# The compression bias as two-column products of high and low parts, placed behind the first group of compression products

## The chip, the cores and the metric

The kernel runs on one core of one Trainium2 chip. The metric is the device time of one execution in microseconds. The engines work side by side, each through its own queue: TensorE (PE for its products, PEld for the weight loads that go before them), VectorE (DVE), ScalarE (ACT), GpSimd (POOL) and SyncE (SP, which here only issues transfers). They wait for each other through semaphores. TensorE's clock is granted at one of two levels, 1.2 or 2.4 GHz.

## What is computed

The kernel is one inference step of one decoder layer: an FFN, a mixer (a short convolution beside a sparse attention), a second FFN, a final norm. There are 512 prompt rows and 8 sample rows. What the change touches is the compression of each sample's 2048 cached rows into 127 summaries, for keys (k) and for values (v):

```python
def compress(rows, w1, w2, pe):
    chunks = rows[...].reshape(b_, n_chunks, CMP_STRIDE, KV_HEADS, HEAD_DIM)
    part = jnp.einsum('bcsgd,rsdh->bcrgh', chunks, w1)
    hid = jnp.einsum('rsd,rsdh->h', pe.reshape(CMP_RATIO, CMP_STRIDE, HEAD_DIM), w1)
    for r in range(CMP_RATIO):
        hid = hid + part[:, r:r + n_cmp, r]
    return jax.nn.silu(hid) @ w2

kc = compress(rows_cmp[:, :, 0], w_cmpk1, w_cmpk2, pe_cmpk)
vc = compress(rows_cmp[:, :, 1], w_cmpv1, w_cmpv2, pe_cmpv)
```

The second line of `hid` is the bias: 128 values for k and 128 for v, the same for every sample. Each is a sum over 2 x 16 x 64 = 2048 products of position code `pe` and weight `w1`.

## The kernel before, in words

Precision of FP32 is kept in two ways. Some products take plain FP32 operands (F32); TensorE runs each as two records. Most take operands that are split in a high part and a low part (type F32R, `fp32r` in the profile): high x high, high x low, low x high are three products, one record each.

The program begins with the compression. SyncE loads the small tables, then `w1` for k and for v (1 MB each), `w2`, and the FFN's inputs. GpSimd gathers the cached rows of a sample into `XC` (two buffers, 2 MB each). For one sample TensorE turns the rows (`turn_rows(n)`, four 128x128 turns each, n = 0 to 3 the k rows and 4 to 7 the v rows of the first sample, 8 to 11 the k rows of the second), ScalarE writes the high part of what was turned (`rows_hi`, tiles XT0h for k and XT1h for v), VectorE the low part (`rows_lo`, XT0l and XT1l), and `first(kk, b)` multiplies them with `w1h` and `w1l`: 48 products of 254 columns. ScalarE adds the bias and takes SILU (`hidden`), `second` multiplies with `w2`. The rows' banks are used again, so the turn of row n waits until VectorE has done row n - 4 (`xt_lo`).

`w1` itself is split too: ScalarE writes `w1h` (`split_w1(0)` for k and `split_w1(1)` for v), GpSimd writes `w1l` behind it.

The order on each engine is written by hand. TensorE: the turns of small tables (`per` holds the position codes, turned into columns that ScalarE copies to `pet`), `hidden_bias(0)`, the turns of rows 0 to 3, `first(0, 0)` with the turns of rows 4 to 11 in it, `hidden_bias(1)`, and then a loop over the samples. ScalarE: the small copies, `split_w1(0)`, `rows_hi(0)`, `split_w1(1)`, `rows_hi(4)`, `rows_hi(8)`, the copy of the bias to `hpe`, `hidden(0, 0)`, the loop. VectorE: `rows_lo(0)`, `rows_lo(4)`, `rows_lo(8)`, the loop. SyncE's queue holds the first FFN loads behind `hpe_done`.

`hidden_bias(k)` is 16 FP32 products of one column: weights `w1[:, k, j, :]` (128 x 128), moving operand one column of `pet`, summed in one column of bank 6.

Behind the compression come FFN, mixer, attention and FFN, all with TensorE as the engine that is busy nearly throughout.

Of the kernel before, what the change touches and what calls it, by code (L numbers as in the profile page):

```python
# [19 lines left out]
F32 = mybir.dt.float32  # L20
F32R = mybir.dt.float32r
I32 = mybir.dt.int32
U32 = mybir.dt.uint32
ALU = mybir.AluOpType
ACT = mybir.ActivationFunctionType
AX = mybir.AxisListType

P = 128
# [92 lines left out]
def build(nc, a):  # L121

    with ExitStack() as ctx:
        base = 16512

        def at(name, off, shape, dt=F32):
            return nc.alloc_sbuf_tensor_at(name, shape, dt, offset=base + off)

        def sem(name):
            return ctx.enter_context(nc.semaphore(name))  # L130
# [3 lines left out]
        X0, W0, T0 = 0, 3 * DC * CHB, 3 * DC * CHB + 2 * 12288 + 2 * 24576  # L134
# [13 lines left out]
        def small(name, shape, dt=F32):  # L148
            n = int(np.prod(shape[1:])) * 4
            t = at(name, o[0], shape, dt)  # L150
            o[0] += (n + 31) // 32 * 32
            return t
# [14 lines left out]
        hpe = small("hpe", [P, 2])  # L167
# [51 lines left out]
        w1 = at("w1", W0, [P, 2, 16, P])  # L219
        w1h = at("w1h", W0 + 57344, [P, 2, 16, P], F32R)  # L220
        w1l = at("w1l", A0 + 16384, [P, 2, 16, P], F32R)
# [1 line left out]
        xrs = at("xrs", T0, [DB, D])  # L223
        SH = [at(f"SH{k}", T0 + 4096 + 2048 * k, [P, KVH, NCMP]) for k in range(2)]
        per = at("per", T0 + 8192, [16, 2, P])
        pet = at("pet", T0 + 9216, [P, 2, 16])
        scr = at("scr", T0 + 10240, [DB, 2 * DCV])
        gnr = at("gnr", T0 + 14336, [44, P])
        ptf = at("ptf", T0 + 14848, [DB, P])
# [37 lines left out]
        bank = ctx.enter_context(nc.psum_tensor("bank", [P, 8, 512], F32))  # L267

        def acc(g):

            return bank[:, 2 * (g % WS):2 * (g % WS) + 2, 0:HT]
# [7 lines left out]
        def halves(xt, n):  # L279


            m = n % 4
            half, s = slice(HD * (m % 2), HD * (m % 2) + HD), m // 2 * 4
            for g in range(KVH):
                yield xt[half, s:s + 4, :, g], bank[HD * g:HD * (g + 1), m, :].rearrange("p (s c) -> p s c", s=4)
# [13 lines left out]
            sem, ("xsq_step", "x_sums", "x_mean_ready", "x_root_ready", "x_diag_ready"))  # L299
        w1_loaded = [sem("w1k_loaded"), sem("w1v_loaded")]  # L300
        hid_done, hid_act, cmp_done, cmp_ev = map(sem, ("hid_done", "hid_act", "cmp_done", "cmp_emptied"))
        pe_tp, pe_ev, hpe_done, hpe_ready = map(sem, ("pe_turned", "pe_emptied", "hpe_done", "hpe_ready"))
        hi_done, lo_done, grp_done, acc_free = map(sem, ("hi_done", "lo_done", "grp_done", "acc_free"))
        xh_done, xl_done, x_step, ssq_ready, std_ready, r_ready = map(
            sem, ("xh_done", "xl_done", "x_step", "ssq_ready", "std_ready", "r_ready"))
# [3 lines left out]
        sc_ready = sem("sc_ready")  # L309
# [315 lines left out]
        def _(act):  # L625
# [30 lines left out]
            act.dma_start(gnr[4 * DC:4 * DC + 12, :], a["conv_w"][0].rearrange("k (c p) -> (k c) p", p=P)).then_inc(gnr_loaded, 16)  # L656

            act.wait_ge(pe_tp, 1)
            act.activation(pet[:, :, :].rearrange("p k j -> p (k j)"), bank[:, 4, 0:32], ACT.Copy).then_inc(pe_ev, 1)
            act.activation(sc[:, :, :, :].rearrange("p c k b -> p k c b"),  # L660
                           bank[:, 4, 64:128].rearrange("p (k c b) -> p k c b", k=2, c=4), ACT.Copy).then_inc(sc_ready, 1)
            act.activation(gn4[:, :, :].rearrange("p k c -> p (k c)"), bank[:, 4, 128:160], ACT.Copy).then_inc(sc_ready, 1)
# [24 lines left out]
            def rows_hi(n, i=0):  # L687

                for n in range(n, n + 4):
                    act.wait_ge(xt_tp, i * 16 + (n + 1))  # L690
                    for dst, src in halves(XTH[n // 4 % 2][n // 8 % 2], n):
                        ins = act.activation(dst, src, ACT.Copy)  # L692
                    ins.then_inc(xt_hi, 1)
# [8 lines left out]
            split_w1(1)  # L702
            rows_hi(4)
            rows_hi(8)
            act.wait_ge(hpe_done, 1)
            act.activation(hpe[:, :], bank[:, 6, 0:2], ACT.Copy).then_inc(hpe_ready, 1)
            act.wait_ge(hpe_ready, 1)
            hidden(0, 0)
            with act.Fori(0, DB // 2 - 1) as i:
# [59 lines left out]
            for t in range(23):  # L769
                if U_M1 + t + 4 < U_M3:  # L770
                    hi(U_M1 + t + 4)
                if 8 <= t < 12:
                    c = t - 8
# [28 lines left out]
            for kk in range(2):  # L802
                act.wait_ge(tp_done, TBC + kk + 1)
                for r in range(2):
                    for g in range(KVH):
                        src = bank[HD * g:HD * (g + 1), 6 + kk, :].rearrange("p (s r c) -> p s r c", r=2, c=PCH)[:, :, r, :]
                        ins = act.activation(xtp[kk][HD * r:HD * (r + 1), :, g, :], src, ACT.Copy)
# [111 lines left out]
            for t in range(QT + 1):  # L919
                p = P if t < QT else DB  # L920
# [6 lines left out]
        def _(dve):  # L927
            tt, ts, stt = dve.tensor_tensor, dve.tensor_scalar, dve.scalar_tensor_tensor
# [6 lines left out]
            def rows_lo(n, i=0):  # L935

                for n in range(n, n + 4):
                    dve.wait_ge(xt_hi, i * 16 + (n + 1))
                    pair = n // 4 % 2, n // 8 % 2
                    for (dst, src), (hi_, _) in zip(halves(XTL[pair[0]][pair[1]], n), halves(XTH[pair[0]][pair[1]], n)):  # L940
                        ins = tt(dst, src, hi_.bitcast(F32), ALU.subtract)  # L941
                    ins.then_inc(xt_lo, 1)

            def compressed(kk, b, i=0):

                dve.wait_ge(cmp_done, i * 4 + (2 * b + kk + 1))
                dst, src = ((kcS, bank[:, 6, 0:NCMP]), (vcS, bank[0:NCMP, 7, 0:P]))[kk]
                dve.tensor_copy(dst[:, bass.ds(i * 2 + b, 1), :].rearrange("p o c -> p (o c)"), src).then_inc(cmp_ev, 1)


            rows_lo(0)
            rows_lo(4)
            rows_lo(8)
            with dve.Fori(0, DB // 2 - 1) as i:
                for b in range(2):
                    rows_lo(8 * b + 12, i)
                    compressed(0, b, i)
                    rows_lo(8 * b + 16, i)
                    compressed(1, b, i)
# [165 lines left out]
            for g in range(KVH):  # L1125
                ins = dve.tensor_copy(qp[HD * g:HD * (g + 1), :, HPG * g:HPG * (g + 1)],
                                      Q[HD * g:HD * (g + 1), :, SEQ:T].rearrange("p j b -> p b j"))
# [243 lines left out]
        def _(pe):  # L1371
            def turn(dst, src):

                n = src.shape[0]
                return pe.transpose(dst, src, ident[0:n, 0:n])  # L1375
# [12 lines left out]

            def hidden_bias(k):

                pe.wait_ge(w1_loaded[k], 16)
                for j in range(16):
                    ins = pe.matmul(bank[:, 6, k:k + 1], w1[:, k, j, :], pet[:, k, j:j + 1], start=(j == 0), stop=(j == 15))  # L1393
                return ins

            def turn_rows(n, i=0):
# [58 lines left out]
                if rows is not None and not every:  # L1455
                    turn_rows(rows + 3, i)

            pe.wait_ge(pe_ev, 1)
            hidden_bias(0)
            for n in range(4):  # L1460
                turn_rows(n)
            pe.wait_ge(sc_ready, 3)
            pe.wait_ge(w1_lo, 1)
            first(0, 0, rows=4, every=True)
            hidden_bias(1).then_inc(hpe_done, 1)
            pe.wait_ge(w2_loaded, 32)
            pe.wait_ge(w1_lo, 2)
            with pe.Fori(0, DB // 2 - 1) as i:
                for b in range(2):
                    first(1, b, i, 8 * b + 12, (0, b))  # L1470
                    first(0, b + 1, i, 8 * b + 16, (1, b))
# [61 lines left out]
            for h in range(2):  # L1533
                ins = pe.matmul(acc(G_ST[0])[:, h, :], ones[:, :], rdg[:, h * HT:(h + 1) * HT], start=True, stop=True)
# [26 lines left out]
            for c in range(4):  # L1561
                ins = turn(bank[0:10, 2, c * P:(c + 1) * P], tail[:, c, :])
# [11 lines left out]
            for b in range(DB):  # L1574
                ins = pe.matmul(bank[0:64, 5, P:P + 1], qpf[:, 64 * b:64 * b + 64], kv[:, 4, SEQ + b:SEQ + b + 1], start=(b == 0), stop=(b == DB - 1))
# [4 lines left out]
            for k in range(5):  # L1580
                ins = pe.matmul(bank[0:64, k, :], zz[:, :], zr[:, :], start=True, stop=False)
# [41 lines left out]
            for kk in range(2):  # L1623
                pe.wait_ge(tp_ev, TBC - 1 + kk)
                for s in range(CH):
                    ins = turn(bank[:, 6 + kk, s * PCH:(s + 1) * PCH], xcp[:, s, kk * P:(kk + 1) * P])
                ins.then_inc(tp_done, 1)
            for kk in range(2):
# [4 lines left out]
                for r in range(2):  # L1633
                    for s in range(8):
                        ins = pe.matmul(bank[:, 5 + kk, 0:KVH * PCMP].rearrange("p (g c) -> p g c", g=KVH), w1p[kk][:, 8 * r + s, :],  # L1635
                                        xtp[kk][:, s, :, r:r + PCMP], start=(r + s == 0), stop=(r == 1 and s == 7))
                ins.then_inc(cph_done, 1)
            pe.wait_ge(cph_act, 1)
            for g in range(KVH):
                ins = pe.matmul(bank[HD * g:HD * (g + 1), 7, 0:PCMP], w2[:, 0, :], shp[0][:, g * PCMP:(g + 1) * PCMP], start=True, stop=True)  # L1640
            ins.then_inc(cpo_done, 1)
            pe.wait_ge(cph_act, 2)
            for g in range(KVH):
                ins = pe.matmul(bank[0:PCMP, 5, P + g * HD:P + (g + 1) * HD], shp[1][:, g * PCMP:(g + 1) * PCMP], w2[:, 1, :], start=True, stop=True)
# [98 lines left out]
            for n, m in enumerate((8, 8, 5)):  # L1743
                for s in range(8 * n, 8 * n + m):
                    c = s * P if s < 16 else PAST + 1 + (s - 16) * P
                    w = P if s < 20 else NCMP
                    ins = turn(bank[0:w, (5, 4, 6)[n], (s - 8 * n) * 64:(s - 8 * n + 1) * 64], ps[:, c:c + w])
# [41 lines left out]
            for t in range(QT + 1):  # L1789
                p = P if t < QT else DB  # L1790
                ins = pe.matmul(bank[0:p, 2, t:t + 1], ssq[:, t * P:t * P + p], ones[:, 0:1], start=True, stop=True)
# [67 lines left out]
```

## Time and profile before

| | us |
|---|---|
| median of 3 runs | 1533.72 (1532.19 to 1534.24) |
| profiled execution | 1533.38 |
| its span in the trace | 1531.6 |
| TensorE busy | 1490.4 (97%) |
| VectorE, ScalarE, GpSimd busy | 617.1, 526.3, 519.2 |

The profile is of one execution. The page gives each engine's busy time, the span in 40 slices with the granted clock of TensorE, and the chain of work that ended last: followed back from the last instruction, at each step to what released it. An instruction group is written as line, engine, operation, tile written <- tiles read. The views used below are the page, the waits, the timeline, the groups of one line, the issues of transfers, and busy times by stretch.

### The profile page before, as it was taken

The numbers are of one execution on the slowest core, as the hardware profiler recorded it, in microseconds if no ns is written. First come the engines' busy times: TensorE is split into PE (matmuls) and PEld (weight loads), VectorE is DVE, ScalarE is ACT, GpSimd is POOL, SyncE is SP. The second block draws the span as 40 slices with busy tenths as digits, with TensorE's granted clock in tenths as the row PEclk, the third lists the DMA queues.
The fourth block names the chain that finished last, engine by engine and source line by source line (L and its number), as shares of the span: only waits on it lengthen the run. The fifth ranks groups of instructions, "written<-read, shape, count | busy, mean of one in ns | idle before, by whom it ended". The sixth has DMA issues, their size and how long they took to land.

```text
span 1531.6 us, 27708 instructions
## 1 busy us (share of the span) xinstructions
PE 1490.4 (97%) x11562; PEld 1387.2 (91%) x11562; DVE 617.1 (40%) x990; ACT 526.3 (34%) x801; POOL 519.2 (34%) x251
## 2 busy tenths in 40 slices
PE   7999999999999999999899998999899999999998
PEld 7999999999999999983376666999899999999997
DVE  4676323410334744942045553221583332023263
ACT  5667422311323221223344443432334432122221
POOL 4330444543444433410000001544444444344440
PEclk9999999999999999999979999999999999999999
DMA  8430232322224423247833331332322232222321
GB/s 299 170 129 36 83 99 93 123 71 81 83 93 138 154 83 100 67 149 281 298 133 131 135 112 42 98 109 82 106 87 84 89 130 93 73 83 82 96 69 56
DMA packets 118668, 173.10 MB, mean 113 GB/s; under 512 B 4823, under 2 KB 112059, under 8 KB 115445
## 3 DMA queue, kind: packets, MB, share of 16 engines
q1 hardware_dynamic: 114924, 121.89, 25.0%
q0 software_dynamic: 3456, 50.33, 8.2%
q8 instruction: 41, 0.67, 0.2%
q14 instruction: 15, 0.12, 0.0%
q10 hardware_dynamic: 232, 0.09, 0.0%
HBM read 168.55 MB, written 7.95 MB: 115 GB/s over the span
## 4 chain that ended last, share of the span: by engine, by line
PE 95%; DMA 2%; ACT 1%; DVE 1%; issue 1%; SPq 0%; ACTq 0%; DVEq 0%
PE bank L1499 71%; PE bank L1441 6%; PE bank L1375 5%; PE bank L1695 2%; PE bank L1663 2%; PE bank L1708 2%; PE bank L1607 2%; DMA GB<-cache_sel_kv,idx 1%; PE bank L1635 1%; PE bank L1393 1%; PE bank L1655 1%; PE bank L1691 1%; PE bank L1710 0%; ACT ptp L836 0%; DMA w<-w_cmpk 0%
## 5 line engine op out<-in xcount | busy, mean ns | idle before, releaser
L531 POOL TENSOR_TENSOR wlo<-raw,whi 128x1024 fp32r<-128x1024 f32 (+3 forms) x183 | 461.0, 2520 | 682.6 <-ACT whi L650 682.2
L650 ACT ACTIVATE whi<-raw 128x1024 fp32r<-128x1024 f32 (+3 forms) x183 | 196.5, 1075 | 672.6 <-PE bank L1499 662.6
L1499 PE MATMUL bank<-xh,whi 128*128 128x260 f32 (+1 forms) x2032 | 409.9, 283 | 1.6 <-issue 1.1
L1499 PE MATMUL bank<-xh,wlo 128*128 128x260 f32 (+1 forms) x2032 | 409.4, 283 | 0.0
L1499 PE MATMUL bank<-xl,whi 128*128 128x260 f32 (+1 forms) x2032 | 408.7, 283 | 0.0
L1499 PEld LDWEIGHTS bank<-xh,whi 128*128 128x128 f32 (+1 forms) x2032 | 312.6, 188 | 3.6 <-issue 2.2
L1499 PEld LDWEIGHTS bank<-xh,wlo 128*128 128x128 f32 (+1 forms) x2032 | 312.4, 188 | 0.3
L1499 PEld LDWEIGHTS bank<-xl,whi 128*128 128x128 f32 (+1 forms) x2032 | 311.5, 188 | 0.3
L1031 DVE TENSOR_TENSOR tmp<-bank,rr 128x520 f32<-128x520 f32 x88 | 61.6, 700 | 284.0 <-PE bank L1499 283.6
L1499 PE MATMUL bank<-hl,whi 128*128 128x260 f32 x704 | 142.1, 283 | 0.0
L1499 PE MATMUL bank<-hh,wlo 128*128 128x260 f32 x704 | 141.5, 282 | 0.0
L1499 PE MATMUL bank<-hh,whi 128*128 128x260 f32 x704 | 141.2, 282 | 0.0
L1499 PEld LDWEIGHTS bank<-hh,wlo 128*128 128x128 f32 x704 | 108.5, 188 | 0.0
L1499 PEld LDWEIGHTS bank<-hh,whi 128*128 128x128 f32 x704 | 108.4, 188 | 0.0
L1499 PEld LDWEIGHTS bank<-hl,whi 128*128 128x128 f32 x704 | 108.3, 188 | 0.0
L1038 DVE TENSOR_TENSOR hl<-tmp,hh 128x520 f32 x44 | 90.8, 2064 | 40.2 <-ACT hh L751 40.2
L522 POOL DMA_INDIRECT GB<-cache_sel_kv,idx x16 | 15.0, 940 | 223.6 <-PE bank L1711 129.4
L1045 DVE SCALAR_TENSOR_TENSOR xT<-bank,xT 128x520 f32<-128x520 f32 x32 | 22.4, 700 | 161.0 <-PE bank L1499 161.0
L941 DVE TENSOR_TENSOR XT0l<-bank,XT0h 64x512 fp32r<-64x512 f32 x64 | 44.1, 690 | 27.3 <-ACT XT0h L692 25.8
L972 DVE TENSOR_TENSOR tmp<-tmp,tmp 128x520 f32<-128x520 f32 x21 | 53.4, 2545 | 0.7
L941 DVE TENSOR_TENSOR XT1l<-bank,XT1h 64x512 fp32r<-64x512 f32 x64 | 44.1, 689 | 21.3 <-ACT XT1h L692 20.7
L850 ACT ACTIVATE sm<-sm,nmx 128x128 f32<-128x128 f32 (+1 forms) x64 | 35.1, 550 | 42.7 <-DVE nmx L1246 42.6
(295 smaller groups left out, 1885.5 us busy)
## 6 DMA issues: line engine op xcount, KB each, us to landing
raw<-ffn_w_gate SPq DMA_DIRECT2D x22, 1024.0 KB, 5.3
raw<-ffn_w_up SPq DMA_DIRECT2D x22, 1024.0 KB, 5.3
raw<-w_mix_in SPq DMA_DIRECT2D x17, 1024.0 KB, 5.1
raw<-ffn_w_down SPq DMA_DIRECT2D x8, 1536.0 KB, 6.5
raw<-ffn_w_down SPq DMA_DIRECT2D x8, 1280.0 KB, 5.8
wt<-win_kv_sample SPq DMA_DIRECT2D x16, 512.0 KB, 3.9
raw<-w_mix_out SPq DMA_DIRECT2D x4, 1024.0 KB, 4.9
win_kv_sample<-state_win_kv SPq DMA_DIRECT2D x1, 4088.0 KB
```

The lines of the kernel that those rows point to most:

```text
L531: pool.tensor_tensor(tile(wlo, w, k, u), raw_tile(u), tile(whi, w, k, u).bitcast(F32), ALU.subtract)\
L650: act.activation(dst, src, ACT.Copy).then_inc(hi_done, 1)
L850: act.activation(v, v, ACT.Exp, bias=nmx[:, n % 2, q:q + 1], scale=SCALE, accum_out=lsm[:, n % 2, q:q + 1]).then_inc(big_exp, 1)
L941: ins = tt(dst, src, hi_.bitcast(F32), ALU.subtract)
L972: ins = tt(ssq[:, :], ssq[:, :], tmp[6][:, :], ALU.add)
L1031: tt(two(dst[:, :]), acc(g), two(rr[:, :]), ALU.mult).then_inc(acc_free, 1)
L1038: tt(hl[:, c, :].rearrange("p o t -> p (o t)"), tmp[1 + j][:, :], hh[:, c, :].rearrange("p o t -> p (o t)").bitcast(F32), ALU.subtract).th ...
L1375: return pe.transpose(dst, src, ident[0:n, 0:n])
L1441: ins = pe.matmul(hid, w[:, kk, j, :], x[kk][b % 2][:, s, r:r + NCMP, :].rearrange("p c g -> p (c g)"), start=(s + r + n == 0), stop=(s == ...
L1499: ins = pe.matmul(acc(g)[0:m, h, :], w[:, u % WS, c, 0:m], x[:, c, h * HT:(h + 1) * HT], start=(c == 0 and n == 0), stop=(c == k - 1 and n ...
L1607: pe.matmul(bank[0:64, q % 5, :], qps[q // 5][:, :], kt[q % 2][:, :], start=False, stop=False, skip_group_check=True).then_inc(kt_used, 1)
L1663: pe.matmul(bank[:, q, 0:(q + 1) * P], qz[:, g, q * P:(q + 1) * P], k[:, 0:(q + 1) * P], start=True, stop=True)\
```

## The change

The bias products take the split weights. `pet` gets a second column for each `j`: column 0 is the position code rounded to F32R (written by ScalarE as before), column 1 what is left of it (written by VectorE, a new subtraction). For each `j` there are two products of two columns, one with `w1h` and one with `w1l`, into two columns of bank 6. VectorE adds the two columns into `hpe`; ScalarE's copy is gone. Both biases now stand behind `first(0, 0)`; before, the first stood ahead of the first turned rows.

```diff
-        pet = at("pet", T0 + 9216, [P, 2, 16])
+        pet = at("pet", T0 + 9216, [P, 2, 16, 2], F32R)
...
             act.wait_ge(pe_tp, 1)
-            act.activation(pet[:, :, :].rearrange("p k j -> p (k j)"), bank[:, 4, 0:32], ACT.Copy).then_inc(pe_ev, 1)
+            act.activation(pet[:, :, :, 0], bank[:, 4, 0:32].rearrange("p (k j) -> p k j", k=2), ACT.Copy).then_inc(pe_ev, 1)
...
             rows_hi(8)
-            act.wait_ge(hpe_done, 1)
-            act.activation(hpe[:, :], bank[:, 6, 0:2], ACT.Copy).then_inc(hpe_ready, 1)
             act.wait_ge(hpe_ready, 1)
...
+            dve.wait_ge(pe_ev, 1)
+            dve.wait_ge(sc_ready, 3)
+            tt(pet[:, :, :, 1], bank[:, 4, 0:32].rearrange("p (k j) -> p k j", k=2), pet[:, :, :, 0].bitcast(F32), ALU.subtract)\
+                .then_inc(pe_lo, 1)
             rows_lo(0)
             rows_lo(4)
             rows_lo(8)
+            dve.wait_ge(hpe_done, 1)
+            dve.tensor_reduce(hpe[:, :], bank[:, 6, 0:4].rearrange("p (k c) -> p k c", k=2), AX.X, ALU.add).then_inc(hpe_ready, 1)
...
             def hidden_bias(k):
 
-                pe.wait_ge(w1_loaded[k], 16)
                 for j in range(16):
-                    ins = pe.matmul(bank[:, 6, k:k + 1], w1[:, k, j, :], pet[:, k, j:j + 1], start=(j == 0), stop=(j == 15))
+                    pe.matmul(bank[:, 6, 2 * k:2 * k + 2], w1h[:, k, j, :], pet[:, k, j, :], start=(j == 0), stop=False)
+                    ins = pe.matmul(bank[:, 6, 2 * k:2 * k + 2], w1l[:, k, j, :], pet[:, k, j, :], start=False, stop=(j == 15))
                 return ins
...
-            pe.wait_ge(pe_ev, 1)
-            hidden_bias(0)
             for n in range(4):
                 turn_rows(n)
             pe.wait_ge(sc_ready, 3)
             pe.wait_ge(w1_lo, 1)
             first(0, 0, rows=4, every=True)
-            hidden_bias(1).then_inc(hpe_done, 1)
             pe.wait_ge(w2_loaded, 32)
             pe.wait_ge(w1_lo, 2)
+            pe.wait_ge(pe_lo, 1)
+            hidden_bias(0)
+            hidden_bias(1).then_inc(hpe_done, 1)
```

TensorE at the program's start, before (XC holds gathered rows, pet the position codes, w_130 the unsplit w1):

```order
L1375 MATMUL bank<-ident,per 128x16 x2
L1375 MATMUL bank<-ident,scr 128x8 x8
L1375 MATMUL bank<-ident,gnr 128x44
L1393 MATMUL bank<-pet,w_130 128x1 x16
L1375 MATMUL bank<-ident,XC_120 128x128 x16
L1441 MATMUL bank<-XT0h_122,w1h 128x254
```

and now:

```order
L1379 MATMUL bank<-ident,per 128x16 x2
L1379 MATMUL bank<-ident,scr 128x8 x8
L1379 MATMUL bank<-ident,gnr 128x44
L1379 MATMUL bank<-ident,XC_120 128x128 x16
L1445 MATMUL bank<-XT0h_122,w1h 128x254
```

The 16 one-column products between the small tables and the rows are gone. TensorE where the first group ends and the loop begins, before:

```order
L1441 MATMUL bank<-XT0l_126,w1h 128x254
L1441 MATMUL bank<-XT0h_122,w1l 128x254
L1375 MATMUL bank<-ident,XC_121 128x128 x4
L1393 MATMUL bank<-pet,w_130 128x1 x16
L1468 UNCONDITIONAL_BRANCH
L1468 ISA
L1441 MATMUL bank<-XT1h_124,w1h 128x254
```

and now (the pair of L1396 and L1397 stands 32 times in a row, 16 for each bias):

```order
L1379 MATMUL bank<-ident,XC_121 128x128 x4
L1396 MATMUL bank<-pet,w1h 128x2
L1397 MATMUL bank<-pet,w1l 128x2
...
L1472 UNCONDITIONAL_BRANCH
L1472 ISA
L1445 MATMUL bank<-XT1h_124,w1h 128x254
```

Where 16 plain products stood, 64 split ones stand. VectorE at the same places (its first work, and what it does ahead of the loop), now:

```order
L931 TENSOR_SCALAR idx<-bank,sub 128x8
L951 TENSOR_TENSOR pet<-bank,pet 128x32
L939 TENSOR_TENSOR XT0l_126<-bank,XT0h_122 64x512 x8
L939 TENSOR_TENSOR XT1l_128<-bank,XT1h_124 64x512 x8
L939 TENSOR_TENSOR XT0l_127<-bank,XT0h_123 64x512 x8
L957 TENSOR_REDUCE hpe<-bank 128x2
L958 UNCONDITIONAL_BRANCH
```

The rows of L951 and L957 are new; on ScalarE the copy of hpe (L706 of before) is gone and nothing else has moved.

## Rows read from the trace of the kernel before

**Rows 1.** The page: busy time by engine, clock by slice, chain by engine.
```profile
PE 1490.4 (97%) x11562; PEld 1387.2 (91%) x11562; DVE 617.1 (40%) x990; ACT 526.3 (34%) x801; POOL 519.2 (34%) x251
...
PEclk9999999999999999999979999999999999999999
...
PE 95%; DMA 2%; ACT 1%; DVE 1%; issue 1%; SPq 0%; ACTq 0%; DVEq 0%
```
**Rows 2.** TensorE's waits, 36 to 260 us (total us, times, longest us).
```profile
PE bank L1375 <- DVE XT1l L941: 1.5, 1, 1.5
PE bank L1534 <- ACT xT L678: 0.7, 1, 0.7
PE bank L1499 <- DVE vcS L948: 0.4, 1, 0.4
```
**Rows 3.** Timeline 0 to 23 us: start, us, group [idle before <- releaser].
```profile
9.72 6.90 PEld L1393 LDWEIGHTS bank<-pet,w 128*128 128x128 f32 x32 [3.83 <-issue]
...
16.36 3.46 PEld L1375 LDWEIGHTS bank<-ident,XC 128*128 128x128 f32 x16
19.01 5.67 DVE L941 TENSOR_TENSOR XT0l<-bank,XT0h 64x512 fp32r<-64x512 f32 x8 [14.88 <-ACT XT0h L692]
...
21.97 0.55 PE L1441 MATMUL bank<-XT0h,w1h 128*128 128x254 f32 x1 [1.75 <-DVE XT0l L941]
```
**Rows 4.** Same timeline, 4.4 to 4.5 us: issues of gather and v weights.
```profile
4.42 1.09 POOL L522 DMA_INDIRECT XC<-cache_cmp_kv,idx  x1 [3.46 <-DVE idx L933]
4.50 1.58 SPq L369 DMA_DIRECT2D w<-w_cmpv  x1
```
**Rows 5.** Issues from 4 to 5 us, last number us to landing.
```profile
XC<-cache_cmp_kv,idx POOLq DMA_INDIRECT x1, 11.0
w<-w_cmpv SPq DMA_DIRECT2D x1, 0.5 KB, 18.6
```
**Rows 6.** Timeline 23 to 43 us, all engines.
```profile
23.16 1.91 ACT L666 ACTIVATE w1h<-w 128x2048 fp32r<-128x2048 f32 x1 [0.35 <-DMA w<-w_cmpv]
...
26.42 5.67 DVE L941 TENSOR_TENSOR XT1l<-bank,XT1h 64x512 fp32r<-64x512 f32 x8 [1.73 <-ACT XT1h L692]
...
32.15 0.46 PEld L1375 LDWEIGHTS bank<-ident,XC 128*128 128x128 f32 x4
32.58 4.36 PEld L1393 LDWEIGHTS bank<-pet,w 128*128 128x128 f32 x32
36.82 0.33 PEld L1441 LDWEIGHTS bank<-XT1h,w1h 128*128 128x128 f32 x1
37.07 0.17 ACT L706 ACTIVATE hpe<-bank 128x2 f32<-128x2 f32 x1 [1.53 <-PE bank L1393]
37.26 1.28 ACT L698 ACT_TABLE_LOAD   x1
42.77 0.44 PE L1414 MATMUL bank<-SH,w 128*64 128x127 f32 x4
```
**Rows 7.** Line 1393, 9.7 to 16.8 and 32.5 to 34.6: ns min/median/max, starts.
```profile
L1393 PEld LDWEIGHTS bank<-pet,w x32: 285/333/333, 9.7 to 16.3; 128*128 128x128 f32 x32
...
L1393 PEld LDWEIGHTS bank<-pet,w x19: 189/192/192, 32.6 to 34.6; 128*128 128x128 f32 x19
```
**Rows 8.** Groups by form: shapes xcount | busy us, mean ns | idle before.
```profile
L1499 PEld LDWEIGHTS bank<-xh,whi 128*128 128x128 f32 x2016 | 311.0, 188 | 3.4 <-issue 2.2 <-DVE vcS L948 0.5 <-DVE xl L979 0.5
L1635 PEld LDWEIGHTS bank<-xtp,w1pv 128*128 128x128 f32 x32 | 6.9, 332 | 0.0
L1499 PEld LDWEIGHTS bank<-xh,whi 128*24 128x24 f32 x16 | 1.6, 101 | 0.2
```
**Rows 9.** Timeline, the turns of scr.
```profile
4.72 0.97 PEld L1375 LDWEIGHTS bank<-ident,scr 8*128 8x128 f32 x8
```
**Rows 10.** Stretches: us, busy PE, PEld, DVE, ACT, POOL; granted clock; DMA share, GB/s.
```profile
25.10:35.34 10.24, 10.24 (x92) 10.24 (x91) 8.65 (x13) 9.97 (x16) 9.76 (x7) 1.00 0.79 269
35.36:42.16 6.80, 6.80 (x34) 6.80 (x34) 2.50 (x5) 3.39 (x6) 1.03 (x3) 0.50 0.97 353
```

More of the change, by code:

```diff
@@ L301, in build @@
         hid_done, hid_act, cmp_done, cmp_ev = map(sem, ("hid_done", "hid_act", "cmp_done", "cmp_emptied"))
-        pe_tp, pe_ev, hpe_done, hpe_ready = map(sem, ("pe_turned", "pe_emptied", "hpe_done", "hpe_ready"))
+        pe_tp, pe_ev, pe_lo, hpe_done, hpe_ready = map(sem, ("pe_turned", "pe_emptied", "pe_lo", "hpe_done", "hpe_ready"))
         hi_done, lo_done, grp_done, acc_free = map(sem, ("hi_done", "lo_done", "grp_done", "acc_free"))
```

## The prediction

> **What bounds the kernel now.** I first read the page: TensorE is busy 97% of the span, the chain that ended last is 95% TensorE, and the clock row is at full level nearly everywhere [rows 1]. So what counts is TensorE's own queue. What is put into it costs time wherever it was not waiting anyway, and what is taken out pays only where nothing else is late next. The second view asks whether a delay at the start can be swallowed later. From 36 to 260 us TensorE waits 2.6 us in all, each time for ScalarE or VectorE finishing something that TensorE itself had started [rows 2]. Those waits move along with it. I take it that a shift at 37 us reaches the end whole.
>
> The third view is the start in order of time [rows 3, 4]. TensorE runs the first bias (32 weight loads, two for each of the 16 FP32 products) from 9.72 to 16.36 us and only then turns cache rows. But the first gathered rows landed 11.0 us after their issue at 4.42, so at 15.42. The first bias therefore stood in a hole: of its 6.64 us only 16.36 - 15.42 = 0.94 us held up the turns. The second bias has no such hole. It begins at 32.58, right behind the last turned rows, and the next compression product loads at 36.82 [rows 6]: 4.24 us on the path.
>
> **Part 1: the first bias leaves the front.** The turns can start 0.94 us earlier. What is late next? ScalarE splits the rows and then has split_w1(1) in its queue, which starts at 23.16 after an idle 0.35 us, because the v weights land 18.6 us after their issue at 4.50, at 23.10 [rows 4 to 6]. With the turns earlier, ScalarE is free 0.94 us sooner and waits 1.29 us in place of 0.35 us. Behind that split nothing is earlier: ScalarE's XT1h, and VectorE's eight XT1l from 26.42 to 32.09. The last turn of the group has to wait for the fourth pair of those eight (rows_lo up to n = 7), and loads at 32.15 [rows 6]. So 32.15 - 32.09 = 0.06 us is all that can come through. I put the gain at 0.06 us. Its ends are 0, and 0.94 if the v weights land earlier and VectorE follows.
>
> The new subtraction for the low part of pet is one 128x32 VectorE instruction early in the program. VectorE is idle 14.88 us before 19.01 [rows 3], so it costs nothing; uncovered it would be some 0.2 us, as ScalarE's copy of hpe with 0.17 [rows 6].
>
> **Part 2: what stands behind the group.** Before: 16 FP32 products = 32 weight loads. Now: 2 x 16 x 2 = 64 products of split type (fp32r), which at 254 columns leave one record each, so 64 weight loads of 128 columns. The trace has no split-type product with fewer than 254 columns, so the price of one must be bounded.
>
> With 2 columns, streaming is nothing and the load decides. Split-type loads take 188 ns with 128 columns and 101 ns with 24 [rows 8], 0.84 ns per column or two cycles at 2.4 GHz. The old bias's plain FP32 loads of 128 columns take 189 ns [rows 7]. A split-type load is thus no cheaper than a plain one, and a stream of them should step as the old bias did. That step is 0.212 us at 1.2 GHz (9.72 to the last start at 9.72 + 6.90 - 0.333 = 16.29, 31 steps [rows 3, 7]) and about 0.11 us at 2.4 GHz (19 loads from 32.58 to 34.6 [rows 6, 7]). The cheapest 128-column loads in the trace are those of the turns of scr: eight in 0.97 us, so at most 0.12 us each at the lower level [rows 9], and I take half of that, 0.06, at the higher. That is my lower bound. The value I take is the old bias's own step, since the durations say that the type makes no difference.
>
> A page speaks against this. The Trainium skill, "TensorE: Matmul & The Clock Gate", section "LDWEIGHTS (loading the stationary operand)", gives a load the number of its columns divided by 1.2 in ns, with no word on the clock level or a 4-byte type. That would be 107 ns for 128 columns at either level, and as an estimate 64 x 0.107 = 6.8 us for the whole bias, 2.6 us more than before. The trace disagrees at the lower level: the same load takes 333 ns there and 189 ns at the upper level [rows 7]. I go by the rows.
>
> **The clock.** It went up at 25.1, stayed up to 35.34, was at half until 42.16, then up again [rows 10]. What TensorE had done before it fell was 2.76 us of one-column products. So the old second bias had about 25 loads at 0.11 (2.75) and 7 at 0.212 (1.48), which is the 4.24 us measured. The new one begins at 32.52 and does the same for its first 25. The 32 that are added all stand behind the fall:
>
> 32 x 0.212 = 6.78 us.
>
> It ends near 32.52 + 2.75 + 39 x 0.212 = 43.54. Before, the 254-column products then ran at half clock from 36.82 to 42.16, 5.3 us. I take the same again behind the longer bias, so no difference. That is chance, not law: at the start the products from 21.97 had full clock at 25.1, after 3.1 us. At half clock a stretch does half its work, so 3.1 in place of 5.3 would give back 1.1 us, and a stretch of 6.8 us as in the row would add 0.7.
>
> **Part 3: bias values to ScalarE.** Before, ScalarE copied them (37.07, 0.17 us), loaded its table for SILU (1.28 us from 37.26) and was ready to start it at 38.54; TensorE wants its result at 42.77 [rows 6]. Now VectorE sums the two columns (about 0.2 us), then ScalarE loads the table as before. All shifts with the bias, and some 4 us less the SILU itself stay as cover. Behind the waiting ScalarE stand XT1h's copies, and behind the waiting VectorE XT1l's; both need rows that TensorE turns only behind the bias. TensorE also no longer waits for w1 at the front, and pe_lo is done long before. SyncE's first FFN weight loads wait for hpe_done and go out some 7 us later; in ScalarE's queue their first use stands behind the whole compression. Cost of all this: nothing. Were the SILU's cover gone it would be some 2 us.
>
> **Sum.** The profiled execution took 1533.38 us (span 1531.6 and 1.8 around it), 0.34 below the median of the runs. 1533.38 + 6.78 - 0.06 = 1540.1.
>
> **Rivals.**
> A. Cheap loads. A split-type load with hardly a column behind it steps like the scr turns. For: nothing in the trace shows such a stream, and at 254 columns the streaming could hide a shorter load. Against: the durations [rows 8]. Bias: 2.76 / 0.06 = 46 at the upper level and 18 x 0.12, together 4.9 us against 4.24, so 1534.0. By the page's 107 ns it would be 1536.0. Both are within 0.2% of before.
> B. The clock holds. Two columns in place of one keep the engine at 2.4 GHz. Then 64 x 0.11 = 7.0 us, end at 39.56, which is 2.7 later than 36.82; but the 5.3 us at half clock are gone, which gives back 2.7. Result 1533.4, not slower. It decides if no fall shows between 32.5 and 43. Against it: even 62-column products (xtp) load at 332 ns, so at the lower level [rows 8].
> C. Both. 64 x 0.06 = 3.8 us, end 36.4, and 2.7 back: 1530.3. With loads at one cycle per column (128/2.4 = 53 ns) it is 3.4 us and 1529.8. This is the case that ends faster. It needs a short bias that is over before the clock answers.
> D. A split-type product of two columns is run in more passes, as the FP32 ones are (two records each, 32 for 16 [rows 7]). 128 loads, 96 added, 20 us: 1553.7. Against: one record each at 254 columns.
> E. The edit at the front pays in full, 0.94 us: 1539.2. That is inside the forecast's own range.
>
> **Chances and range.** Forecast (with E) 0.82, A 0.08, B 0.05, C 0.02, D 0.03. The forecast's own spread: if the 32 added loads ran at the upper level after a later fall, 32 x 0.11 = 3.5 us, 1536.9; if the clock fell at once, some 25 x 0.1 = 2.5 more, 1542.6. Range 1536.0 to 1543.0. A measurement of this kernel can tell about 0.2%, 3.1 us. Faster 0.03, same 0.12, slower 0.85.
>
> **What would show it.** In the changed kernel's profile: turns from about 15.5 us; ScalarE waiting more than 1 us for the v weights before its split at 23.2; the last turn still at about 32.1; 64 loads of pet products from 32.5 to about 43.5, steps of 0.11 and then 0.212; the clock at half in most of them and some 5 us beyond; the loop's first product near 43.5 in place of 36.8; and every later stage about 6.7 us later. I am wrong if the step at half clock is at or below 0.12 (A), if the clock never falls there (B), or if the last turn comes well before 32 us.

## The result, and the profile after

| | before | changed |
|---|---|---|
| median | 1533.72 us (1532.19 to 1534.24, 5 runs) | 1540.39 us (1539.49 to 1540.92, 5 runs) |
| profiled execution | 1533.38 us | 1540.39 us |
| its span | 1531.6 us | 1538.6 us |

The ratio of changed to before is 1.0046, 95% interval 1.0031 to 1.0060: slower by 0.5%, some 7 us, a small change but clear of the noise. The forecast was 1540.1.

The timeline of the changed kernel answers to [rows 3, 6]: start and duration in us, then the group, and in brackets the engine's idle time before it and what ended that.

```profile
15.55 3.08 PEld L1379 LDWEIGHTS bank<-ident,XC 128*128 128x128 f32 x16 [9.63 <-DMA XC<-cache_cmp_kv,idx]
16.71 5.09 ACT L692 ACTIVATE XT0h<-bank 64x512 fp32r<-64x512 f32 x8 [5.27 <-PE bank L1379]
23.28 1.92 ACT L666 ACTIVATE w1h<-w 128x2048 fp32r<-128x2048 f32 x1 [1.49 <-DMA w<-w_cmpv]
26.54 5.66 DVE L939 TENSOR_TENSOR XT1l<-bank,XT1h 64x512 fp32r<-64x512 f32 x8 [2.87 <-ACT XT1h L692]
32.26 0.42 PEld L1379 LDWEIGHTS bank<-ident,XC 128*128 128x128 f32 x4 [0.27 <-DVE XT1l L939]
32.65 0.19 PEld L1396 LDWEIGHTS bank<-pet,w1h 128*128 128x128 f32 x1
...
35.33 0.23 PEld L1396 LDWEIGHTS bank<-pet,w1h 128*128 128x128 f32 x1
35.44 0.33 PEld L1397 LDWEIGHTS bank<-pet,w1l 128*128 128x128 f32 x1
...
43.54 0.33 PEld L1397 LDWEIGHTS bank<-pet,w1l 128*128 128x128 f32 x1
43.76 0.33 PEld L1445 LDWEIGHTS bank<-XT1h,w1h 128*128 128x128 f32 x1
```

The turns start at 15.55, when the rows are there, in place of 16.36. ScalarE then waits 1.49 us for the v weights (0.35 before). VectorE's XT1l ends at 32.20, and TensorE, which now comes early, waits 0.27 us for it: the last turn loads at 32.26, before at 32.15. The front gave nothing. The bias takes from 32.65 to 43.76, 11.11 us in place of 4.24, and the loop's first product comes 6.94 us later than at 36.82.

By stretch (length; busy PE, PEld, DVE, ACT, POOL; clock; DMA share and GB/s), to be held against [rows 10]:

```profile
25.30:35.40 10.10, 9.97 (x84) 9.21 (x82) 8.59 (x13) 9.83 (x16) 9.70 (x7) 1.00 0.79 272
35.50:49.00 13.50, 13.50 (x64) 13.50 (x65) 2.58 (x6) 3.13 (x5) 1.00 (x3) 0.50 0.48 171
49.10:60.00 10.90, 10.90 (x95) 10.60 (x95) 7.05 (x12) 6.83 (x11) 5.04 (x5) 1.00 0.59 200
```

The half-clock stretch is 13.5 us in place of 6.8. Its last 5.3 us are 254-column products and one group of turns, as many as before (25 loads in both). From 49.1 on the clock is up again. These rows of the changed kernel are ScalarE's table load, VectorE's sum, ScalarE's SILU, and TensorE's first use of its result:

```profile
35.64 1.28 ACT L698 ACT_TABLE_LOAD   x1
44.00 0.16 DVE L957 TENSOR_REDUCE hpe<-bank 128x2 f32<-128x4 f32 x1 [6.10 <-PE bank L1397]
44.20 0.47 ACT L698 ACTIVATE SH<-bank,hpe 128x254 f32<-128x254 f32 x1 [7.27 <-DVE hpe L957]
49.66 0.44 PE L1418 MATMUL bank<-SH,w 128*64 128x127 f32 x4
```

How far the shift carries is read from the first and the last start of the FFN products (ns min/median/max, then starts). Before:

```profile
L1499 PEld LDWEIGHTS bank<-xh,whi x2032: 101/188/193, 163.6 to 1460.2; 128*128 128x128 f32 x183, 128*24 128x24 f32 x2
```

and in the changed kernel:

```profile
L1503 PEld LDWEIGHTS bank<-xh,whi x2032: 101/188/193, 170.6 to 1467.2; 128*128 128x128 f32 x183, 128*24 128x24 f32 x2
```

The shift is 7.0 us at the first and 7.0 at the last: later waits took none of it. (Further half-clock stretches between the two are not alike, 3.4 us from 752 us before and 6.8 from 755.6 now. They stand where TensorE also waits for gathered rows, and left no mark on the shift.)

### The profile page after: what moved, and what is told of

Its sections match the earlier page's. It is cut to its first block, busy times and chain, and to the rows that moved or that the text cites. A ratio compares the mean times of both kernels' runs of the same rounds, so it can differ in the third digit from the quotient of the medians.

```text
span 1538.6 us, 27709 instructions
## 1 busy us (share of the span) xinstructions
PE 1491.7 (97%) x11562; PEld 1387.7 (90%) x11562; DVE 617.3 (40%) x992; ACT 526.0 (34%) x800; POOL 518.7 (34%) x251
## 3 DMA queue, kind: packets, MB, share of 16 engines
HBM read 168.55 MB, written 7.95 MB: 115 GB/s over the span
## 4 chain that ended last, share of the span: by engine, by line
PE 94%; DMA 3%; ACT 1%; DVE 1%; issue 1%; SPq 0%; ACTq 0%; DVEq 0%
PE bank L1503 70%; PE bank L1445 6%; PE bank L1379 5%; PE bank L1699 2%; PE bank L1667 2%; PE bank L1611 2%; PE bank L1712 2%; DMA GB<-cache_sel_kv,idx 1%; DMA w<-w_cmpv 1%; PE bank L1639 1%; PE bank L1659 1%; PE bank L1695 1%; PE bank L1714 0%; DVE XT1l L939 0%; ACT ptp L834 0%
## 5 line engine op out<-in xcount | busy, mean ns | idle before, releaser
L1379 PE MATMUL bank<-ident,XC 128*128 128x128 f32 x256 | 41.3, 289 | 9.6 <-DMA XC<-cache_cmp_kv,idx 9.5
```

## The experiments

The theory: the bias costs by the number of its 128-column weight loads, at the clock in which they run, and the first bias was nearly free only because it stood in an idle front. The rivals are the new form of the products, and the front as a thing that counts by itself. "Before" and ratios below are always against runs of the kernel before on the same chip.

**e1_order_only.** The order alone.

```diff
-            pe.wait_ge(pe_ev, 1)
-            hidden_bias(0)
             for n in range(4):
...
             first(0, 0, rows=4, every=True)
-            hidden_bias(1).then_inc(hpe_done, 1)
             pe.wait_ge(w2_loaded, 32)
             pe.wait_ge(w1_lo, 2)
+            pe.wait_ge(pe_ev, 1)
+            hidden_bias(0)
+            hidden_bias(1).then_inc(hpe_done, 1)
```

> The products of before (16 FP32 products of one column per bias), but both biases behind first(0, 0); no low parts, no sum on VectorE. Theory (the place costs: 32 weight loads leave a hole and join the path, whatever their type): 64 loads from 32.6 to about 43.5 us, the loop 6.8 us later than before, 1540.3, equal to the changed kernel within 0.5 us. Rival (the two-column split form costs part of it): under 1537.

1539.91 us, ratio 1.0040 (1.0027 to 1.0053). The 32 FP32 products leave 64 loads from 33.04 on, and the loop's first product is at 43.69:

```profile
L1393 PEld LDWEIGHTS bank<-pet,w x64: 190/333/338, 33.0 to 43.5; 128*128 128x128 f32 x64
```

The loop's first product comes 6.87 us later than before, against 6.94 in the changed kernel. The order alone makes the whole loss.

**e2_form_only.** The form alone, at the place of before and for the second bias only. The first bias stays FP32 in front.

```diff
-            hidden_bias(1).then_inc(hpe_done, 1)
             pe.wait_ge(w2_loaded, 32)
             pe.wait_ge(w1_lo, 2)
+            pe.wait_ge(pe_lo, 1)
+            split_bias(1).then_inc(hpe_done, 1)
```

> The order of before; the second bias alone in the new form (32 split products of two columns, waiting for w1_lo 2, summed by VectorE), the first bias stays FP32 at the front. Theory: 32 loads in place of 32 loads, same steps of 0.11 and 0.21 us, nothing moves: 1533.7, within 0.5 us of before. Rival (the form is dearer or the wait for the low part of w1 or the sum on VectorE holds): 1536 or more.

1532.86 us against 1533.03, ratio 0.9999 (0.9990 to 1.0009). Within 1.5 us, the width of the interval to either side, the form costs nothing and gives nothing. In the profiled execution all 32 loads stand ahead of the clock's fall, 192 ns each, the first at 33.98 and the last at 37.44. The clock came up only at 28.0, where before had it at 25.1 with the same work ahead of it, and its half-clock stretch was short:

```profile
28.20:38.10 9.90, 9.90 (x89) 9.90 (x88) 9.33 (x14) 8.86 (x13) 8.05 (x10) 1.00 0.75 259
38.40:41.60 3.20, 3.20 (x17) 3.20 (x16) 0.23 (x2) 1.26 (x3) 0.00 (x0) 0.50 0.77 259
```

So the moment at which the clock rises, and with it the one at which it falls, differs between executions of the same work.

**e3_half_loads.** The changed kernel with the products with `w1l` left out.

```diff
-                    pe.matmul(bank[:, 6, 2 * k:2 * k + 2], w1h[:, k, j, :], pet[:, k, j, :], start=(j == 0), stop=False)
-                    ins = pe.matmul(bank[:, 6, 2 * k:2 * k + 2], w1l[:, k, j, :], pet[:, k, j, :], start=False, stop=(j == 15))
+                    ins = pe.matmul(bank[:, 6, 2 * k:2 * k + 2], w1h[:, k, j, :], pet[:, k, j, :], start=(j == 0), stop=(j == 15))
```

> The changed kernel without its 32 products with w1l (the low part of the weights is left out of the bias). Theory: 32 loads fewer, all at the lower clock, 32 x 0.213 = 6.8 us: 1533.6, the time of before, though the first bias is gone from the front. Rival (the new start of the clock, or the missing cover at the front, is a cost of its own): over 1535.

1532.49 us, ratio 0.9992 (0.9982 to 1.0002). 32 loads between 32.5 and 37.0 do what 32 did before, with nothing in front, so the empty front is no cost by itself:

```profile
L1396 PEld LDWEIGHTS bank<-pet,w1h x32: 190/192/333, 32.5 to 37.0; 128*128 128x128 f32 x32
```

**e4_narrow_loads.** The changed kernel with half the weight columns in each product, those with `w1l` likewise. Half of the bias is left out.

```diff
-                    pe.matmul(bank[:, 6, 2 * k:2 * k + 2], w1h[:, k, j, :], pet[:, k, j, :], start=(j == 0), stop=False)
+                    pe.matmul(bank[0:64, 6, 2 * k:2 * k + 2], w1h[:, k, j, 0:64], pet[:, k, j, :], start=(j == 0), stop=False)
...
```

> The changed kernel with bias products over the first 64 of the 128 weight columns (half of the bias is left out). Theory (the load decides, two cycles per column): steps of about 0.055 and 0.107 us in place of 0.11 and 0.213; with about 2.7 us at the upper level some 49 loads fit before the clock falls and the last 15 take 1.6: the bias lasts 4.3 us in place of 11.2, 6.9 us less than the changed kernel, 1533.5. Rival (a fixed cost per product decides): the steps stay near 0.11 and 0.21 and the time near 1540.4.

1533.05 us, ratio 1.0001 (0.9992 to 1.0011).

```profile
L1397 PEld LDWEIGHTS bank<-pet,w1h x32: 136/138/138, 33.0 to 36.7; 128*64 128x64 f32 x32
```

The 64 loads step by about 0.06 us ((36.7 - 33.0) / 31 / 2) in place of 0.11: the price is in the load's columns. The expectation had the last 15 loads behind the clock's fall. Here none was, the longest took 138 ns, so the step of half loads at the lower level was not seen.

**e5_wide_moving.** The changed kernel with 32 columns moving in place of two, those with `w1l` likewise. The bias it adds is not the right one.

```diff
-                    pe.matmul(bank[:, 6, 2 * k:2 * k + 2], w1h[:, k, j, :], pet[:, k, j, :], start=(j == 0), stop=False)
+                    pe.matmul(bank[:, 6, 32 * k:32 * k + 32], w1h[:, k, j, :], pet[:, k, :, :].rearrange("p j c -> p (j c)"), start=(j == 0), stop=False)
...
```

> The changed kernel with all 32 columns of pet moving in each bias product in place of two (the bias is therefore not the reference's). Theory (columns beside a 128-column load are free): steps of 0.11 and 0.213 us as before, 1540.4 within 0.7. Rival (streaming counts, or 32 columns keep the clock up): for streaming 64 x 30 columns / 1.2 to 2.4 GHz = 0.8 to 1.6 us more, 1541.5 to 1542; with the clock up throughout 7.0 us of bias and no half-clock stretch behind, 1533.7.

1539.80 us, ratio 1.0047 (1.0030 to 1.0065), the same as the changed kernel's 1.0046. The loads run from 32.9 to 43.9 with the same median:

```profile
L1397 PEld LDWEIGHTS bank<-pet,w1l x32: 192/333/333, 33.0 to 43.9; 128*128 128x128 f32 x32
```

Up to 32 columns that stream beside a 128-column load are free, and 32 of them do not keep the clock up either.

**e8_after_warm.** The changed kernel with its idle front filled: 24 products of the identity with itself ahead of the turns and 4 behind the first turns. Their results are not used.

```diff
+            def warm(n):
+                for _ in range(n):
+                    pe.matmul(bank[:, 7, 0:P], ident[:, :], ident[:, :], start=True, stop=True)
+
+            warm(24)
             for n in range(4):
                 turn_rows(n)
+            warm(4)
```

> The changed kernel with its idle front filled: 24 FP32 products of the identity with itself ahead of the turned rows and 4 behind the first four. Theory (there VectorE's XT1l, which hang on the landing of the v weights, end at 32.2 whatever TensorE does): the clock is up early, TensorE only waits longer inside first(0, 0), the bias still begins at about 32.6, 1540.4 within 1. Rival (the front counts): 1538 or less.

1539.70 us, ratio 1.0047 (1.0028 to 1.0066). The clock did go up early: the 16 turn records load in 1.73 us in place of 3.08.

```profile
15.57 1.73 PEld L1379 LDWEIGHTS bank<-ident,XC 128*128 128x128 f32 x16 [1.76 <-DMA XC<-cache_cmp_kv,idx]
```

The bias still begins at 32.6 and the loop's first product comes at 44.17. So a faster front is worth nothing to this kernel, where the v weights and VectorE are late next.

**e6_bias_mixed.** From before: the second bias spread among wide products, three of its products (six loads) in each step of `first(0, 0)` from the third on.

```diff
                     if every:
                         turn_rows(rows + s)
+                        if s >= 2:
+                            bias = hidden_bias(1, range(3 * (s - 2), min(16, 3 * (s - 1))))
+                            if s == 7:
+                                bias.then_inc(hpe_done, 1)
...
-            hidden_bias(1).then_inc(hpe_done, 1)
```

> Before, with the 16 FP32 products of the second bias spread in threes behind the turned rows of first(0, 0) from its third step on, so that they stand among 254-column products. Theory (what makes the bias dear is also that the clock falls in it and stays down for 5.3 us behind it): 32 loads at 0.11 cost 3.5 in place of 4.24, and the half-clock stretch goes, worth 2.7: 3.4 us faster than before, 1530.3, no clock fall between 25 and 60 us. Rival (the clock falls anyway, or the loads cost the same among wide products): 1533.7.

1529.91 us against 1533.03, ratio 0.9978 (0.9968 to 0.9989). No clock fall between 26 and 60 us:

```profile
26.00:35.00 9.00, 9.00 (x81) 9.00 (x81) 7.85 (x12) 8.71 (x15) 8.65 (x6) 1.00 0.69 226
35.00:60.00 25.00, 25.00 (x217) 24.39 (x217) 18.93 (x29) 19.05 (x31) 8.91 (x14) 1.00 0.64 236
```

The loop's first product loads at 34.71 instead of 36.82, and at full clock. The ratio gives the 3.4 us of the theory (0.22% of 1533; by the interval 1.7 to 4.9). The profiled execution gives more, and part of that is not the mix: its clock was up by the first product at 21.96, in the profile of before only at 25.1, with the same work ahead. A product's load and the third group of turns, first here, then before:

```profile
22.18 0.19 PEld L1441 LDWEIGHTS bank<-XT0h,w1l 128*128 128x128 f32 x1
24.97 0.46 PEld L1375 LDWEIGHTS bank<-ident,XC 128*128 128x128 f32 x4
```
```profile
22.32 0.33 PEld L1441 LDWEIGHTS bank<-XT0h,w1l 128*128 128x128 f32 x1
26.42 0.46 PEld L1375 LDWEIGHTS bank<-ident,XC 128*128 128x128 f32 x4
```

No mixed product has run by then, and the turns are already 1.45 us early. Of the 2.11 us at the loop 0.66 is left for the cheaper bias loads. With the missing half-clock stretch, 5.3 / 2 = 2.7 by estimate, that is 3.4.

**e7_mixed_warm.** e6_bias_mixed with a filled front, one wide product between every two of the first bias.

```diff
+            warm(8)
             pe.wait_ge(pe_ev, 1)
-            hidden_bias(0)
+            for j in range(0, 16, 2):
+                hidden_bias(0, range(j, j + 2))
+                warm(1)
             for n in range(4):
                 turn_rows(n)
+            warm(4)
```

> As e6_bias_mixed, and TensorE's idle time at the front is filled: 8 FP32 products of the identity with itself (128 columns) behind the turns of the small tables, one between every two products of the first bias, and 4 behind the first turned rows; their results are not used. Theory: the clock is up before 15 us, the first bias ends by about 15 us in place of 16.4, the turns follow the landing at 15.5 and first(0, 0) runs at full clock from its start: 0.9 us from the turns and up to 1.5 us from the clock, 1528.0. Rival (the front is held by the landing of the v weights and by VectorE behind it, as in the changed kernel): 1530.

1531.07 us, ratio 0.9994 (0.9983 to 1.0004): a miss, 3 us above the 1528.0 of the theory and no better than the rival's 1530. The 12 runs scatter from 1527.77 to 1534.59, and the profiled one is the fastest of them, so its trace cannot show what made the others slow. What it shows is that the clock fell in the middle of the first bias, and that with eight products more in it the turns began only at 17.41, 1.05 later than before:

```profile
17.41 2.80 PEld L1375 LDWEIGHTS bank<-ident,XC 128*128 128x128 f32 x16
```

In this execution the filling had itself become the front's longest piece. That this is the cause of the miss is likely, as e9_mixed_warm2, without those eight products, has all its runs below 1529, but it is not shown.

**e9_mixed_warm2.** The same, with nothing put between the bias products and three products in place of four behind the turns.

```diff
+            warm(8)
             pe.wait_ge(pe_ev, 1)
             hidden_bias(0)
             for n in range(4):
                 turn_rows(n)
+            warm(3)
```

> As e6_bias_mixed, with 8 FP32 products of the identity with itself ahead of the first bias and 3 behind the first turned rows, none between the bias products (their results are not used). Theory: nothing at the front ends later than in e6_bias_mixed; where the clock is up when the first bias runs, its end moves from 16.4 to as early as 13.5, the turns start at 15.5, and first(0, 0) is at full clock from its start: 0.9 to 2.4 us faster, 1528.5. Rival (the front is held by the landings and the clock is down again by 21 us): 1530, no difference from e6_bias_mixed.

1527.69 us against 1533.81, ratio 0.9961 (0.9947 to 0.9974), faster than both kernels.

```profile
9.87 3.86 PEld L1393 LDWEIGHTS bank<-pet,w 128*128 128x128 f32 x32 [0.41 <-issue]
15.55 3.27 PEld L1375 LDWEIGHTS bank<-ident,XC 128*128 128x128 f32 x16 [1.83 <-DMA XC<-cache_cmp_kv,idx]
```

The first bias takes 3.86 us in place of 6.90 and is done before the rows land. Its interval overlaps that of e6_bias_mixed, with which it shared no run; that the filled front is worth something beside the mixing is seen in the rows, not settled by the times.

**e10_both_mixed.** No bias in front, both among the wide products in fours (eight loads in each of the eight steps), all as FP32 products.

```diff
                     if every:
                         turn_rows(rows + s)
+                        bias = hidden_bias(s // 4, range(4 * (s % 4), 4 * (s % 4) + 4))
+                        if s == 7:
+                            bias.then_inc(hpe_done, 1)
```

> No bias at the front, as in the changed kernel; both biases as FP32 products, in fours behind the turned rows of each of the eight steps of first(0, 0). Theory: against e6_bias_mixed 32 loads more on the path at mostly 0.11 us (3.5 us), less the 0.9 us by which the turned rows start earlier: 2.6 us over e6_bias_mixed, 1532.5, and some 7 us under the changed kernel (no fall of the clock between 30 and 60 us). Rival (what costs is the lost place in the idle front, whatever the products stand among): over 1536.

1547.32 us, ratio 1.0085 (1.0072 to 1.0099). The theory missed by 15 us. The rival's bound (over 1536) was met, but the time is 7 us above the changed kernel's too, and a lost place in front, which that kernel has lost as well, does not explain it:

```profile
L1393 PEld LDWEIGHTS bank<-pet,w x64: 333/333/337, 23.1 to 51.5; 128*128 128x128 f32 x64
```

Every one of the 64 loads took 333 ns. This mix began while the clock was still down, and the clock did not rise for the 28 us that it lasted. The loads are at 333 ns until 55.1 and at 192 from 55.7. The 254-column products in it ran at half speed too. (The profiled execution took 1550.15 us, the longest of five.)

**e11_both_late.** The same products in sevens, behind the last five steps only.

```diff
+                        if s >= 3:
+                            for n in range(7 * (s - 3), min(32, 7 * (s - 2))):
+                                bias = hidden_bias(n // 16, [n % 16])
```

> As e10_both_mixed, but the 32 FP32 products of both biases stand in sevens behind the last five steps of first(0, 0), so that none runs before the clock has gone up at about 25 us. Theory (the mix of e10_both_mixed cost 14 us because it began at the lower clock and kept it from rising until the mix was over; once up, a mix holds it): clock up at about 25 us and kept, 64 loads at 0.11 us, first product of the loop near 37.5 us, 1532.5. Rival (so many narrow products drop the clock wherever they stand): a fall inside the mix and 1537 or more.

1542.48 us, ratio 1.0065 (1.0041 to 1.0089): the rival, over 1537 with a fall inside the mix. The timeline shows the loads of the bias alone:

```profile
27.29 1.64 PEld L1393 LDWEIGHTS bank<-pet,w 128*128 128x128 f32 x14
29.99 1.64 PEld L1393 LDWEIGHTS bank<-pet,w 128*128 128x128 f32 x14
33.49 3.11 PEld L1393 LDWEIGHTS bank<-pet,w 128*128 128x128 f32 x14
38.62 3.11 PEld L1393 LDWEIGHTS bank<-pet,w 128*128 128x128 f32 x14
```

The clock went up at about 24.9, as it should, held for two groups of fourteen, and fell at about 31.7. Narrow products are thus not harmless among wide ones: six loads to six wide products kept the clock (e6_bias_mixed, e9_mixed_warm2), fourteen to six lost it. Whether eight to six, begun at the high level, would have kept it was not tried.

## Why the prediction was right

- **The front.** Forecast: turns 0.94 us earlier, 0.06 us through. Measured: 0.81 us earlier, nothing through, since the v weights were ready at 23.28 in place of 23.16 and all that hangs on them moved with it (last turn 32.26). e8_after_warm shows it a second way. Rival E fell with it.
- **The load decides.** Forecast: steps of 0.11 and 0.212 us, by the durations of split-type loads in other groups. Measured: 0.11, and (43.76 - 35.44) / 39 = 0.213. e4_narrow_loads and e5_wide_moving show that it is the load's columns and not the streaming of up to 32 columns. Rival A fell: the step at the lower level is 0.213, not 0.12. Rival D fell: the 64 products left 64 loads. The Trainium skill, "TensorE: Matmul & The Clock Gate", section "LDWEIGHTS (loading the stationary operand)", prices a load at its columns divided by 1.2 in ns, so 107 ns here. The trace is near that at the upper level (0.11) and at twice that at the lower (0.213). (The 189 ns that I read for the old loads are the shortest; their median is 192 [rows 7].)
- **Where the clock falls.** Forecast: after 25 loads, with 39 behind. Measured: 25 and 39. Rivals B and C fell with it. That the count came out exactly is luck: the two profiled executions happened to have the clock up at the same time, 25.1. In e1_order_only 29 loads, 3.2 us of them, ran at the upper level, and in e2_form_only and e4_narrow_loads the whole stream did, the fall coming about 4.2 us after its first load. So 2.76 us of products with few columns is not what the fall hangs on. The 5.3 us of wide products at half clock came as assumed, by the same luck (in e2_form_only the whole half-clock stretch was 3.4 us); this part of the sum rested on one earlier example only. What else decides the moment stays open. The times move little with it: e1_order_only, with its later fall, is within 0.5 us of the changed kernel.
- **The chain to ScalarE.** Forecast: no cost, with the table loaded behind the wait. Measured: no cost, but the table was loaded at 35.64, in the wait for the bias, so the cover is larger than I said (SILU at 44.20, wanted at 49.66).
- **The shift reaches the end.** Forecast: whole. Measured: 6.94 us at the loop, 7.0 at the first FFN product, 7.0 at the span's end. The waits I had read ended at 260 us of 1532; that nothing behind them took part of the shift was assumed, and came true.
- **The sum.** 6.78 - 0.06 = 6.72 forecast, 7.01 measured between the two profiled executions. Of the 0.29 between them 0.13 is the front (the bias starts 0.07 later, not 0.06 earlier), 0.09 the steps (6.87 for 6.78), and 0.07 comes later on.
- **Which part of the change.** All of it is the order (e1_order_only), none the form (e2_form_only), as the sum had it.

## What to carry to other kernels

Before moving work off an engine's front, look whether it stands in a hole: here 6.6 us of products delayed the rows behind them by 0.9, and moved behind a full queue the same number of loads cost 6.9 (e1_order_only). Price products with few moving columns by their weight loads, and by the clock they will have at that point, the ones behind them included. Where such products must stand on the path, spread them thinly among wide ones and only once the clock is up; look at the load durations in the trace before trusting it, and at more than one execution, since the clock's rise here came anywhere from before 22 to 28 us with the same work ahead of it.

## What the runs showed of the hardware that was not expected

- A mix of six 254-column products, four turns and eight one-column FP32 records kept the clock from rising for 28 us when it began at the lower level (e10_both_mixed), while a mix with six one-column records held the upper level (e6_bias_mixed). Against the changed kernel the loop's first product comes 7.95 us later (51.71 for 43.76). Of this 5.3 us are the wide products and turns of `first(0, 0)`, which ran at half speed throughout, and 2.5 the bias (8 groups of 1.71 us, 13.7 for 11.1).
- The clock column in the table of stretches stands at 1.00 ahead of the first recorded change, though the loads there take 333 ns, as in e10_both_mixed:

```profile
25.00:53.00 28.00, 28.00 (x133) 28.00 (x133) 10.91 (x16) 11.24 (x19) 10.72 (x10) 1.00 0.42 148
```

The duration of a weight load (188 to 192 ns or 333 ns for 128 columns) is the surer sign.
- In the changed kernel the turns ran alone after 9.63 us of idle time, and yet the first six products, from 20.94, ran at full clock (loads of 0.19 us). The clock was down again from 21.7 to 25.0 us:

```profile
21.70:25.00 3.30, 3.30 (x18) 3.30 (x18) 1.93 (x3) 1.81 (x2) 0.00 (x0) 0.51 1.06 368
```
